# Gathering each expert pass's tokens with TensorE instead of through a table in DRAM

## The diff under test

The table in DRAM, its clearing (6 stores), the 4 scatters and the 7 loads of tokens are gone. In every pass but the last, VectorE makes the 0/1 matrix of the next pass at the start. TensorE multiplies it with the 256 rows in on-chip memory behind the second up piece (24 matmuls of 256 columns; 16 in the first pass), into banks 6 and 7. ScalarE copies the two banks to `stage`, and VectorE turns that with 3 transposes of 128 partitions. TensorE's down products, which use the same banks, wait for the copy.

```diff
-        slot_i = sb("slot_i", [P, 2, 2], I32)
+        rel = sb("rel", [P, 2, 2])
...
-        xtok = vec[0:CAP, 0:D]
-
-        xs = nc.dram_tensor("expert_tokens", ((ROUNDS * NE + 1) * CAP, D), F32, kind="Internal").ap()
+        stage = vec[:, 0:KT * CAP]
...
-            clear_at = {("D0", 3): (xs_rows, 0, 8, 0), ("F0", 6): (xs_rows, 0, 8, 1), ("F0", 7): (xs_rows, 8, 16, 0),
-                        ("F0", 8): (xs_rows, 8, 16, 1), ("F0", 9): (xs_rows, 16, NI, 0), ("F0", 10): (xs_rows, 16, NI, 1),
-                        ("D0", 5): (ys_rows, NE - 1, ROUNDS * NE, 0), ("D0", 6): (ys_rows, NE - 1, ROUNDS * NE, 1)}
+            clear_at = {("D0", 5): (ys_rows, NE - 1, ROUNDS * NE, 0), ("D0", 6): (ys_rows, NE - 1, ROUNDS * NE, 1)}
...
-                    if u == 14 and not last:
-                        if straight and n == 0:
-                            sp.wait_ge(xs_rd, 64)
-                        else:
-                            sp.wait_ge(m_x, n * 2 + 2)
-                        tokens_load(xs[(n + 1) * CAP:(n + 2) * CAP, :] if straight else
-                                    xs[bass.ds((n + 1) * CAP, CAP), :])
...
-            for t in range(2):
-                for c in range(2):
-                    pool.indirect_dma_start(xs, bass.IndirectOffsetOnAxis(ap=slot_i[:, c, t:t + 1], axis=0),
-                                            htok[:, t, :], None).then_inc(xs_rd, 16)
...
+                if not last:
+                    act.wait_ge(m_gat, n + (GT + 1))
+                    act.wait_ge(m_x, n * 2 + 2)
+                    act.activation(stage[:, 0:512], ps[6][:, :], ACT.Copy)
+                    act.activation(stage[:, 512:768], ps[7][:, 0:256], ACT.Copy).then_inc(m_stage, 1)
...
+                else:
+                    dve.wait_ge(m_gat, n + GT)
+                    dve.wait_ge(m_sel, n * 3 + 2)
+                    for t in range(2):
+                        ins = dve.tensor_scalar(sel[:, t, :], cv("iota"), rel[:, 0, t:t + 1], None, ALU.is_equal)
+                    ins.then_inc(m_sel, 1)
+                    dve.wait_ge(m_sel, n * 3 + 3)
+                    for t in range(2):
+                        ins = dve.scalar_tensor_tensor(out=sel[:, t, :], in0=cv("iota"), scalar=rel[:, 1, t:t + 1],
+                                                       in1=sel[:, t, :], op0=ALU.is_equal, op1=ALU.add)
+                    ins.then_inc(m_sel, 1)
+                    dve.wait_ge(m_sel, n * 3 + 4)
+                    dve.tensor_scalar(rel[:, :, :], rel[:, :, :], -float(CAP), None, ALU.add).then_inc(m_sel, 1)
...
-                    dve.wait_ge(x_full, n * 16 + 16)
+                    dve.wait_ge(m_stage, n + 1)
                     for t in range(GT):
-                        for q in range(4):
-                            ins = dve.transpose(xg[32 * q:32 * q + 32, :, 32 * t:32 * t + 32],
-                                                vec[32 * t:32 * t + 32, D // 4 * q:D // 4 * (q + 1)]
-                                                .rearrange("p (i c) -> p c i", c=KT))
+                        ins = dve.transpose(xg[:, :, 32 * t:32 * t + 32],
+                                            stage[:, 256 * t:256 * t + 256].rearrange("p (i c) -> p c i", c=KT))
...
+            def gather_next(n, few):
+
+                pe.wait_ge(m_ya, n + 1)
+                pe.wait_ge(m_yb, n + 1)
+                if few:
+                    pe.wait_ge(tok_rd, 2)
+                pe.wait_ge(m_sel, n * 3 + 4)
+                for t in range(LIGHT // 32 if few else GT):
+                    o = 256 * (t % 2)
+                    for h in range(2):
+                        for q in range(4):
+                            ins = pe.matmul(ps[6 + t // 2][32 * q:32 * q + 32, o:o + 256],
+                                            sel[:, h, 32 * t:32 * t + 32], htok[:, h, 256 * q:256 * q + 256],
+                                            start=(h == 0), stop=(h == 1))
+                ins.then_inc(m_gat, 1)
...
+                    if k == 1 and not last:
+                        gather_next(n, straight and n == 0)
...
-                pe.wait_ge(m_ya, n + 1)
-                pe.wait_ge(m_yb, n + 1)
+                if last:
+                    pe.wait_ge(m_ya, n + 1)
+                    pe.wait_ge(m_yb, n + 1)
+                else:
+                    pe.wait_ge(m_stage, n + 1)
```

More of the change, by code:

```diff
@@ L491, in build_kernel @@
         s_zero = sem("item_rows_cleared")
-        idx_rd = sem("item_rows_ready")
-        xs_rd = sem("token_rows_stored")
-        x_full = sem("expert_tokens_loaded")
+        m_stage = sem("gathered_tokens_staged")
         y_st = sem("expert_output_stored")
@@ L834, in _ @@
                       "O1": (a["od_w_out"], 0)}
-            xs_rows = xs.rearrange("(n p) d -> p n d", p=CAP)
             def rows_clear(table, n0, n1, z):
@@ L897, in unit_load @@
                 sp.dma_start(to, src).then_inc(full, 16)
-            def tokens_load(rows):
-                sp.dma_start(xtok, rows).then_inc(x_full, 16)
             sp.sem_inc(y_st, 16)
@@ L1062, in _ @@
                     .then_inc(f_hl, 1)
-            pool.wait_ge(s_zero, 128)
+            pool.wait_ge(s_zero, 32)
             rotate("L1")
             att_pool("A1")
-            pool.wait_ge(tok_rd, 2)
-            pool.wait_ge(s_zero, 128)
-            pool.wait_ge(idx_rd, 1)
-            for t in range(2):
-                for c in range(2):
-                    pool.indirect_dma_start(xs, bass.IndirectOffsetOnAxis(ap=slot_i[:, c, t:t + 1], axis=0),
-                                            htok[:, t, :], None).then_inc(xs_rd, 16)
             pool.wait_ge(items_rd, 3)
@@ L1078, in _ @@
             pool.wait_ge(y_st, last_n * 16 + 16)
-            pool.wait_ge(xs_rd, 64)
             pool.wait_ge(bidx_rd, 1)
@@ L2048, in _ @@
             ch.after(dve.tensor_reduce(ro[:, 22, 1, 0:2], R(15), AX.X, ALU.add))
-            dve.tensor_scalar(slot_i[:, :, :], ro[:, 22, :, 0:2], float(NE * CAP), None, ALU.add).then_inc(idx_rd, 1)
+            dve.tensor_scalar(rel[:, :, :], ro[:, 22, :, 0:2], float(NE * CAP - CAP), None, ALU.add).then_inc(m_sel, 1)
             dve.wait_ge(items_rd, 3)
```

## What the kernel has to compute

```python
def moe_swiglu(h, router, w1, w3, w2):
    t = h.reshape(-1, D)                        # 256 tokens x 1024
    logits = (t @ router).astype(jnp.float32)
    top_val, top_idx = lax.top_k(logits, TOP_K) # 2 of 8 experts
    gates = jax.nn.softmax(top_val, axis=-1)
    ...
    xb = t[slot_tok].reshape(nb, MOE_BLOCK, D)  # each expert's tokens, gathered

    def one_block(args):
        xi, e = args
        return (jax.nn.silu(xi @ w1[e]) * (xi @ w3[e])) @ w2[e]

    yb = lax.map(one_block, (xb, block_e)).reshape(cap, D)
    out = jnp.zeros_like(t).at[slot_tok].add(yb * slot_g[:, None].astype(yb.dtype))
```

## Where the time went without the edit

| | us |
|---|---|
| median of 3 runs | 1707.97 (1706.49 to 1708.66) |
| the profiled execution | 1709.59 |
| its span | 1707.3 |
| TensorE busy in the span | 1641.2 (96%) |
| VectorE busy | 706.9 (41%) |
| ScalarE busy | 387.5 (23%) |
| GpSimd busy | 200.4 (12%) |
| packets of SyncE's queue, share of 16 engines | 73.1% |

### Its profile

The page is one execution under the profiler, slowest core; times in us unless marked ns, Lnnn a source line. Parts: engine busy times, 40 slices in busy tenths (PEclk is TensorE's granted clock), DMA queues, the critical chain, the costliest instruction groups (busy, mean ns, idle before and its releaser), DMA issues.

```text
span 1707.3 us, 28985 instructions
## 1 busy us (share of the span) xinstructions
PE 1641.2 (96%) x12492; PEld 927.9 (54%) x12492; DVE 706.9 (41%) x1243; ACT 387.5 (23%) x778; POOL 200.4 (12%) x265
## 2 busy tenths in 40 slices
PE   7999989999999999999999998999999999999967
PEld 4777657888888888656844433433333333333312
DVE  4634786699955675363323030030210302203006
ACT  4423684432212223366210000001000000000010
POOL 2326231011101110433000000000000000000010
PEclk9999999999999999999999999999999999999999
DMA  9646301455576876131779999999999999999996
GB/s 357 218 144 211 122 2 48 150 185 192 176 265 226 274 253 219 50 136 57 325 299 426 425 407 427 403 426 424 406 425 410 417 425 396 426 413 411 426 424 251
DMA packets 117736, 498.33 MB, mean 292 GB/s; under 512 B 6704, under 2 KB 44592, under 8 KB 93040
## 3 DMA queue, kind: packets, MB, share of 16 engines
q1 hardware_dynamic: 114224, 490.68, 73.1%
q0 software_dynamic: 1920, 5.77, 1.0%
q10 hardware_dynamic: 1472, 0.11, 0.1%
HBM read 474.13 MB, written 22.41 MB: 291 GB/s over the span
## 4 chain that ended last, share of the span: by engine, by line
PE 77%; DMA 15%; DVE 3%; ACT 2%; POOL 2%; issue 1%; SPq 0%; POOLq 0%; ACTq 0%; DVEq 0%
PE ps L2686 22%; PE ps L2725 9%; DMA ring<-in_moe_w 7%; PE ps L2478 7%; PE ps L2479 7%; PE ps L2480 7%; DMA ring_up<-in_moe_w 5%; PE ps L2731 4%; PE ps L2313 2%; DMA ring_hi<-in_moe_w 2%; PE ps L2299 2%; PE ps L2229 2%; PE ps L2343 2%; PE ps L2231 2%; PE ps L2230 2%; DMA ring<-in_ada_w 2%
## 5 line engine op out<-in xcount | busy, mean ns | idle before, releaser
L2082 DVE TENSOR_TENSOR ring_aside<-ring_aside,ps 128x448 f32<-128x448 f32 x48 | 29.0, 616 | 495.0 <-PE ps L2686 492.5
L2686 PE MATMUL ps<-ring_up,ring 128*32 128x448 f32 x2096 | 202.2, 543 | 6.5 <-DMA ring_up<-in_moe_w 6.5
L2686 PE MATMUL ps<-ring 128*32 128x448 f32 x1808 | 175.8, 544 | 12.7 <-DMA ring<-in_moe_w 12.0
L2686 PEld LDWEIGHTS ps<-ring_up,ring 128*32 128x32 f32 x2096 | 72.4, 110 | 134.0 <-issue 122.5
L2686 PEld LDWEIGHTS ps<-ring 128*32 128x32 f32 x1808 | 62.3, 111 | 123.4 <-issue 104.6
L1402 ACT ACTIVATE ytok<-ps 64x512 f32<-64x512 f32 x15 | 8.9, 593 | 526.9 <-PE ps L2731 438.0
L2478 PE MATMUL ps<-hTh,fsa 128*128 128x512 f32 x328 | 127.7, 389 | 0.3 <-DVE hTl L1860 0.3
L2480 PE MATMUL ps<-hTl,fsa 128*128 128x512 f32 x328 | 127.6, 389 | 0.0
L1291 ACT ACTIVATE fsa<-ring 128x1024 fp32r<-128x1024 f32 (+2 forms) x73 | 68.8, 944 | 233.3 <-PE ps L2480 232.2
L1450 DVE SCALAR_TENSOR_TENSOR scr<-ring,scond,scr 128x512 f32<-128x512 f32 x140 | 120.1, 892 | 1.2
L2686 PE MATMUL ps<-ring_hi,ring 128*32 128x448 f32 x1120 | 107.9, 539 | 3.1 <-DMA ring_hi<-in_moe_w 3.1
(11 more groups left out here) (383 smaller groups left out, 2746.3 us busy)
## 6 DMA issues: line engine op xcount, KB each, us to landing
ring_up<-in_moe_w SPq DMA_DIRECT2D x69, 1792.0 KB, 32.8
ring<-in_moe_w SPq DMA_DIRECT2D x62, 1792.0 KB, 32.3
ring_hi<-in_moe_w SPq DMA_DIRECT2D x40, 1792.0 KB, 32.1
ring<-in_ada_w SPq DMA_DIRECT2D x23, 2048.0 KB, 8.0
ring_o<-in_moe_w SPq DMA_DIRECT2D x20, 1792.0 KB, 32.5
ring<-in_ffn_w_gate SPq DMA_DIRECT2D x11, 1024.0 KB, 5.4
ring<-in_ffn_w_up SPq DMA_DIRECT2D x11, 1024.0 KB, 8.1
ring<-in_ev_w_in SPq DMA_DIRECT2D x5, 2048.0 KB, 7.9
```

The source lines that it names most:

```text
L2686: ins = pe.matmul(ps[b][32 * q:32 * q + 32, 0:FC], xg[:, k, 32 * t:32 * t + 32], w[:, 4 * FC * s + FC * q:4 * FC * s + FC * (q + 1)], star ...
```

## Expected

TensorE and DMA were taken to bound the middle passes, and the arrival of the last weights the end. Saved DMA time of 7 to 21 us, likeliest 13, lands the last piece earlier: 1695 us, range 1684 to 1705.

## Timing with the edit

Run time went down by 0.64%.

| | before | after |
|---|---|---|
| median of 4 runs each, us | 1707.63 (1706.49 to 1708.66) | 1696.39 (1696.15 to 1697.86) |
| the profiled execution, us | 1709.59 | 1696.15 |
| its span, us | 1707.3 | 1694.2 |
| TensorE busy | 1641.2 | 1652.1 |
| VectorE busy | 706.9 | 672.9 |

The ratio is 0.9936, 95% interval 0.9919 to 0.9953: 11.2 us less by the medians. The two profiled spans differ by 13.1 us, of which about 1.6 us are not the change's. The first expert product starts at 855.07 us before and at 853.50 after, so the profiled execution of before is 1.57 us behind even there, though both are level at 600 us. In attention work that the change doesn't touch, between 750 and 770 us, before had a granted clock of 0.95 and 0.88 (two stretches of 10 us), and after 1.00 in both.

A forecast was written before the change was run, and what follows sets the result against it.

The forecast's parts named there:

- Both TensorE and DMA are at their limit in the middle: Middle passes: TensorE 108.2 us a full pass without a gap, queues at share 1.01 and 426 GB/s; weights set the last pass's end.
- A gather is 2.6 us of TensorE time in a full pass: TensorE in each full pass: 48 records of 256 columns add 2.6 us, 1.7 us in the first pass.
- The last pass starts 5 to 9 us later: Four or five full passes show the added TensorE work whole; the last pass, needing about 72 of over 100 us, has slack.
- A token load costs 0.9 to 2.3 us of DMA time: DMA queues: 0.39 MB a load, dip to 404 GB/s shared with the output store; seven loads make 6 to 16 us.
- The scatters cost up to 4.9 us: DMA engines: the scatters' 2.1 MB are 4.9 us at most, less since the first pass has room at share 0.90.
- the clearing (forecast at nothing): Dense stage: clearing the rows costs nothing, since TensorE sets the pace there.
- The gather only starts the last pass later: Loads run ahead into the 8 slots, so the last piece lands earlier by the DMA sum, 7 to 21 us, likeliest 13.
- Stalls around the gather: Waits of 6 us and more around each gather start the last pass 45 us late, near 1720 us; slower had chance 0.08.
- VectorE's transposes are off the path: VectorE's shorter transposes, like ScalarE's copies, were said to be off the path; no size given.

## Review

### Why the prediction was right in its time, and wrong in three of its steps

The kernel was forecast at 1695 us and took 1696.39 us. The main cause is that the arrival of the last weights sets the end of the kernel, and that the 7 loads of tokens, each 0.39 MB into 96 of the 128 partitions, took far more of the DMA engines' time than their bytes. With those loads alone put back into the changed kernel the time was 1.0012 of before (1.0001 to 1.0024), so the gain was gone; with the same bytes loaded into 128 partitions it was 0.9936 (0.9919 to 0.9952), the same as without any load. So the gain is not the table's, nor that of tokens staying on chip, but comes of doing without a transfer of an unlucky shape. What makes the shape costly was not shown. The Trainium skill, "DMA: Bandwidth & Descriptors", section "The descriptor swizzle", says that in a 128-partition transfer each of the 16 engines writes one port of the on-chip memory. That 96 rows break this pairing, so that several engines meet at one port, would fit; no run here looks at ports. The Trainium skill's rule for the highest bandwidth, "128 partitions, ≥1 MiB per DMA" ("DMA: Bandwidth & Descriptors", section "Rules for kernel authors"), agrees with these two runs in its first half; its second half made no difference here, as 0.39 MB in 128 partitions left the rate at 425 GB/s.

Point by point:

- *Both TensorE and DMA are at their limit in the middle, DMA alone in the last pass, and the end follows the last piece.* Held for the kernel before. The last piece landed at 1695.34 us before and 1682.20 after, and in both 3.67 us of products were left behind it.
- *A gather is 2.6 us of TensorE time in a full pass.* Held: 2.59 us, and the full pass went from 108.2 to 110.8 us.
- *The last pass starts 5 to 9 us later, since four or five full passes show the gather whole.* This step failed. Four or five times 2.6 us would be 10 to 13, so the sum isn't one, and the delay was 3.9 us (from the first expert product to the last pass 738.3 us before and 742.3 after). TensorE waited for weights in the kernel before, which the forecast left out: in that stretch it was idle for 12.9 us, and for 2.9 after. With more weights there, the gathers filled waits.
- *A token load costs 0.9 to 2.3 us of DMA time; 6 to 16 us for seven, and 7 to 21 with the scatters, likeliest 13.* The load's term was too small. The prediction read the dip from 426 to 404 GB/s over 50 us, 2.6 us, and shared it between the load and the output store without a reason; the whole dip and 0.9 us of bytes would have been 3.5. (The sum with the scatters is 6 to 21 by its own terms, not 7.) The changed kernel still has the store and moves 425 to 426 GB/s, so the store has no dip: the load has it all. From 1200 to 1300 us before moved 41.60 MB and after 42.58. The missing 0.98 MB are 2.3 us at 426 GB/s, and with 0.9 us for the load's own bytes a load is 3.2 us. Seven are 22 us, if each costs this.
- *The scatters cost up to 4.9 us.* With clearing and scatters put back as well as the loads, the ratio was 1.0020, with the loads alone 1.0012, and the intervals overlap: nothing that can be seen, for the clearing (forecast at nothing) either.
- *The gather only starts the last pass later, which has slack; the last piece lands earlier by the whole of the DMA time saved.* This step failed. The 8 slots run full: from 1400 to 1600 us the changed kernel moved 80.16 MB (39.91 and 40.25 in its two halves) where 426 GB/s would be 85.2, so about 12 us of DMA time were lost, though the output stores' share of that wasn't set apart. From 900 to 950 us, too, it moved only 390 GB/s where before had 425, which is 4 us. With the gather's matmuls and copies left out, the kernel took 9 us less (ratio 0.9884 against 0.9936), of the 12.9 us by which the last pass then started earlier.
- It was luck that the errors cancel. The loads' 22 us and the scatters' 4.9 us of bytes, less about 12 and 4 not used, are some 11, against 11.2 by the medians and 11.6 by the traces (13.14, of which 1.57 were lost ahead of the expert passes). The forecast of 13 was near for the wrong reasons. The totals agree: from the first expert product to the last piece, before moved 342.94 MB in 840.3 us and after 338.14 MB in 828.7, 4.8 MB and 11.6 us less. At 426 GB/s the 4.8 MB alone are 11.3 us, so the dips that went away were as long as the idle time that came. That doesn't make the bytes the cause: the loads' 2.75 MB went back into 128 partitions at no cost that can be seen.
- *Stalls around the gather as the way to a slower kernel.* They didn't come: one product follows the other at its usual pace there.
- *VectorE's transposes are off the path.* Held as far as the runs show: the 12 of before took 7.9 us a pass and the 3 of after 1.7, TensorE was busy without a gap beside both (50.00 of 50 us from 1300 to 1350), and with the loads back no saving by the short ones is left.

### What to carry to other kernels

When DMA engines read fully busy but move fewer bytes than in the stretch beside it, look for the small transfer in that stretch and ask for its shape before asking for its bytes; here the same 0.39 MB cost nothing that could be seen in 128 partitions and about 3.2 us of DMA time in 96. Before building a way around a transfer, try the transfer in another shape: the gather itself cost 9 us, and a kernel with the old table and loads into 128 partitions might keep those as well, which wasn't tried. In a pipeline whose two sides are nearly level (in the kernel before 108.2 us of TensorE in a full pass, against an estimate of 107.5 for supply: 44.0 MB of weights at 426 GB/s are 103.4, the load 3.2, the store 0.9), relief on one side pays only until the buffers are full.

### What the runs showed of the hardware that was not expected

- Weights were read at 425 to 426 GB/s for over 250 us in the changed kernel (1150 to 1400 us). A load of 96 rows of 4 KB among them brought this down to 223 to 309 GB/s in the worst slices of 1 us, while the engines' share over the 50 us around it stayed at 1.01. Neither the source (a table, or an input) nor the rows (4 KB, or twice as many of 2 KB) changed that; the number of partitions did (128 rows of 3 KB: 425 GB/s).
- A store of the same 96 partitions by 4 KB to DRAM in the same queue showed no dip: 425 to 426 GB/s with it.
- In one of two executions of the same instructions the granted clock stood at 0.50 to 0.52, the lower of its two levels (1.2 GHz of 2.4), from 759 to 762 us and at 0.78 in the microsecond behind. TensorE had been busy for 0.25, 0.88 and 0.00 us of the three microseconds ahead of that. The other execution had the same pause (0.21, 0.92 and 0.00) and kept 1.00 throughout. Some 3 us at half the clock are about as much as the 1.57 us between the two at the first expert product.
